# Tile 1's output blocks moved from tile 3's stage to tile 2's, with the slots they hold

## The chip, the cores and the metric

The kernel runs on the 8 cores of one Trainium2 chip. Each core works on its own two sequences and nothing is exchanged. The metric is device time in microseconds of the slowest core, the median of several runs. In a core, TensorE (PE) multiplies, VectorE (DVE), ScalarE (ACT) and GpSimd (POOL) do the work on elements, and SyncE (SP) issues most of the DMAs. Engines run their own instruction streams in order and meet at semaphores.

## The reference

One residual block on `x` (16, 2048, 1024), cut to what matters here:

```python
h = rmsnorm(x) * (1 + scale) + shift              # scale, shift, gate from c @ w_ada
z = h @ w_in                                      # sc_b, sc_c, sc_v, sc_g, rg_v, rg_g, m_a, m_b
u   = causal_dwconv3(sc_c * sc_v)
y_a = (sc_b * u * silu(sc_g)) @ sc_w_out          # mixer A, width 1024
v   = causal_dwconv4(rg_v)
y_b = (rg_lru(v) * silu(rg_g)) @ rg_w_out         # mixer B, width 1280, recurrence over time
merged = sigmoid(m_a + b0) * y_a + sigmoid(m_b + b1) * y_b
x = rmsnorm_final(x + gate * (merged @ w_out))
```

## The kernel before

A core's 4096 rows are cut into 8 tiles of 512 rows (`TT`), numbered 0 to 7. `program()` writes one list of items, and PE walks it in that order. An item is a letter, a block number and a tile; below, R8@2 is item R, block 8, of tile 2. P: normalise 128 rows of `x`. T: transpose them into `hT`. R: two groups of recurrence inputs (`rv`, `rg`). G: the small gate products. A and B: two groups each of mixer A (`zc`, `zv`; `zg`, `zb`). Z: merge gates. Y: the two mixers' output projections, whose results POOL's `merge` adds into `merged`. L: load 128 rows of `x` for the residual. O: output block, 128 rows of `merged @ w_out`, two groups of 8 matmuls. An R, A, B, Z or O item is 16 matmuls of 128x512 and a Y item 18. Each group fills one of 8 PSUM banks, taken in turn, and `fresh()` waits until the bank's last reader is done.

Items of neighbouring tiles are interleaved by strings: `PAIR` (tiles 0 and 1), `THIRD` (tile 2's R, G, A, B, with tile 3's P and T), `FOURTH` and `MIXR` (tile i's R and G with tile i-1's Z and Y), and `MIXA`. The order of the other engines' work is written out by hand: `ORDERS` has one letter for each step of ACT, DVE, POOL and SP, and `in_turn` hands each letter its next item. So an engine that waits holds all that stands behind it.

An O item after PE: DVE multiplies each of the two groups by the gate (`t1_gate`), POOL adds `x` in two halves (`t1_add_half`, for tiles 0 and 1), ACT squares and sums (`o_square`), DVE and POOL make the inverse root (`o_mean`, `o_rstd`), DVE scales (`o_norm`), and SP stores 512 KB (`store`). Tile 1 is special: its merged result lies in ring slot 3 (`MERGED_1`), its mixer-A product in slot 4 (`PA_1`), and after that product is read, slot 4 holds the O items' rows in two halves: O0@1 and O2@1 use one (`r0`), O1@1 and O3@1 the other (`r1`). O2@1's `t1_gate` therefore waits for O0@1's store.

Weights come in pieces of 1 MB (R, A) or 1.06 MB (M, for Z and Y) from a bf16 copy in DRAM (`wsc`), in the order of use, into ring slots 0 to 4. `place_pieces` gives a piece the slot that comes free; `reload` on SP waits for the slot's last user and issues the load. Slots 3 and 4 come back when tile 1's four O items are done:

```python
            if it == ("O", 1, 3):
                after[MERGED_1] = [("oo", 2 * (self.n[it] + 1))]
                after[PA_1] = [("d_out_r0", 32), ("d_out_r1", 32)]
```

Pieces that are read as float32 the first time are cast by POOL's DMA queue and written back (`save`, on SP) for later tiles. Rows of `x` use three buffers in turn (`x_slot`); `load_x` waits until the buffer's last user is done. Tile 3's transposes (`turn`, on SP) wait for P3@3 and for B4@2.

Of the kernel before, what the change touches and what calls it, by code (L numbers as in the profile page):

```python
# [1754 lines left out]
```

## Time and profile before

| | us |
|---|---|
| median of 3 runs | 1443.27 |
| lowest, highest run | 1441.71, 1524.06 |
| profiled execution | 1442.1 |
| its span, slowest core (6) | 1440.6 |
| its eight cores, span | 1431.1 to 1440.6 |

The profiled execution took 1442.1 us, 1.5 us more than the span from the first to the last instruction on core 6. Waits in the profile are read as "idle before, and what ended it". The cores form two groups: 0, 2, 5 and 7 end at 1431 to 1432 us, and 1, 3, 4 and 6 at 1439 to 1441 us.

### The profile page before, as it was taken

What the parts mean: (1) busy time and instruction counts of PE and PEld (TensorE: products, weight loads), DVE (VectorE), ACT (ScalarE), POOL (GpSimd) and SP (SyncE); (2) the same over time, 40 slices, a digit from 0 to 9 for tenths busy, and PEclk for the clock granted to TensorE, in tenths of its full rate; (3) what the DMA queues carried; (4) which work ended last, traced back from release to release, by engine and by line L of the source; (5) the groups of instructions that cost most, each with busy time, mean ns of one, the idle gap of its engine ahead of it and who ended that gap; (6) DMA issues with size and microseconds to landing.
All of it is one profiled execution on the core that took longest, in us unless ns stands there. A gap on an engine that the chain in (4) does not pass through costs nothing.

```text
span 1440.6 us, 23499 instructions; the slowest of 8 cores (1431.1 to 1440.6 us)
## 1 busy us (share of the span) xinstructions
PE 1381.0 (96%) x6416; PEld 631.7 (44%) x6544; DVE 1004.1 (70%) x1476; ACT 859.3 (60%) x1285; POOL 402.5 (28%) x627
## 2 busy tenths in 40 slices
PE   1899999999999999999999999999999999999998
PEld 1444444444444444444444444444444444444443
DVE  2568998763579897786687786876578765777513
ACT  3237678763467868853688437874488735883312
POOL 3334443323345652311123181220022211121011
PEclk9999999999999999999999999999999999999999
DMA  9999999896956446576347784376445764345521
GB/s 201 181 193 228 220 213 202 175 243 191 222 210 198 155 139 223 172 224 193 125 151 192 224 293 150 130 211 213 160 139 187 207 209 152 123 147 171 189 94 73
DMA packets 72312, 263.78 MB, mean 183 GB/s; under 512 B 30196, under 2 KB 30324, under 8 KB 52344
## 3 DMA queue, kind: packets, MB, share of 16 engines
q1 hardware_dynamic: 63224, 227.80, 48.2%
q0 software_dynamic: 8960, 34.47, 16.0%
q8 instruction: 56, 0.92, 0.3%
q14 instruction: 72, 0.59, 0.2%
HBM read 251.11 MB, written 39.33 MB: 202 GB/s over the span
## 4 chain that ended last, share of the span: by engine, by line
PE 85%; DMA 9%; DVE 2%; issue 2%; ACT 1%; POOL 1%; SPq 0%; DVEq 0%; POOLq 0%; ACTq 0%
PE bank L790 57%; PE bank L883 9%; PE bank L897 7%; PE bank L877 7%; DMA ring_s<-wall 3%; DMA wout_s<-x 2%; PE bank L863 2%; PE bank L854 2%; DMA ring_s<-wsc 2%; PE bank L825 1%; DMA wsc<-ring_s 1%; DMA ring_s<-wm 1%; DMA out<-ring_s 1%; DVE vbuf_s L1221 1%; DVE sgb_s L1252 0%
## 5 line engine op out<-in xcount | busy, mean ns | idle before, releaser
L790 PE MATMUL bank<-hT_s,ring_s 128*128 128x512 bf16 x3964 | 889.7, 380 | 10.1 <-DMA ring_s<-wsc 3.5
L790 PEld LDWEIGHTS bank<-hT_s,ring_s 128*128 128x128 bf16 x4048 | 396.0, 98 | 486.1 <-issue 11.1
L1221 DVE SCALAR_TENSOR_TENSOR vbuf_s<-rbuf_s,cst_s,vbuf_s 128x512 f32<-128x512 f32 x240 | 195.9, 816 | 82.2 <-ACT rbuf_s L990 64.1
L883 PE MATMUL bank<-prg_s,ring_s 128*128 128x512 bf16 x600 | 140.6, 379 | 0.5
L1457 POOL TENSOR_TENSOR merged_s<-ubuf_s,gbuf_s 128x512 bf16<-128x512 f32 x56 | 82.4, 1472 | 181.1 <-DVE gbuf_s L1305 166.0
L967 ACT ACTIVATE pbuf_s<-bank 128x512 f32<-128x512 f32 x64 | 37.9, 592 | 148.7 <-PE bank L790 129.2
L1004 ACT ACTIVATE vbuf_s<-bank,cst_s 128x512 f32<-128x512 f32 x80 | 61.9, 774 | 76.2 <-PE bank L790 72.5
L1276 DVE TENSOR_TENSOR_SCAN gx_s<-gx_s,hst_s 128x512 f32<-128x512 f32 x80 | 102.8, 1294 | 0.2
L877 PE MATMUL bank<-pa_s,ring_s 128*128 128x512 bf16 x425 | 101.0, 379 | 0.4
L897 PE MATMUL bank<-wout_s,merged_s 128*128 128x512 bf16 x438 | 99.9, 379 | 0.5
L883 PEld LDWEIGHTS bank<-prg_s,ring_s 128*128 128x128 bf16 x610 | 59.7, 98 | 72.0
L1080 ACT ACTIVATE ubuf_s<-bank,prm_s 128x512 f32<-128x512 f32 x64 | 43.9, 686 | 79.3 <-PE bank L790 79.2
L1297 DVE SCALAR_TENSOR_TENSOR ubuf_s<-ubuf_s,bank 128x512 f32<-128x512 f32 x64 | 43.7, 683 | 58.7 <-PE bank L877 58.3
L1259 DVE SCALAR_TENSOR_TENSOR gx_s<-gx_s,vbuf_s 128x512 f32<-128x512 f32 x80 | 62.8, 790 | 26.6 <-ACT gx_s L1050 26.4
L1266 DVE TENSOR_TENSOR gx_s<-gx_s 128x512 f32<-128x512 f32 x80 | 67.1, 871 | 15.5 <-ACT gx_s L1073 15.0
L1032 ACT ACTIVATE vb_s<-vbuf_s 128x512 bf16<-128x512 f32 x80 | 50.1, 628 | 46.1 <-DVE vbuf_s L1221 44.6
L1172 DVE TENSOR_TENSOR pbuf_s<-bank,pbuf_s 128x512 f32<-128x512 f32 x64 | 43.9, 686 | 43.5 <-PE bank L790 37.2
L1181 DVE SCALAR_TENSOR_TENSOR ubuf_s<-pbuf_s,prm_s,ubuf_s 128x512 f32<-128x512 f32 x64 | 50.6, 790 | 33.5 <-ACT ubuf_s L974 20.0
L1444 POOL COPY hst_s<-gx_s 128x1 f32<-128x1 f32 x80 | 35.8, 448 | 119.4 <-DVE gx_s L1276 118.4
L1041 ACT ACTIVATE gx_s<-bank,prm_s 128x512 f32<-128x512 f32 x80 | 54.8, 686 | 22.8 <-PE bank L863 17.4
L1305 DVE SCALAR_TENSOR_TENSOR gbuf_s<-gbuf_s,bank 128x512 f32<-128x512 f32 x64 | 43.8, 685 | 35.3 <-PE bank L883 34.9
L897 PEld LDWEIGHTS bank<-wout_s,merged_s 128*128 128x128 bf16 x448 | 43.8, 98 | 52.8 <-issue 0.2
(157 smaller groups left out, 1767.1 us busy)
## 6 DMA issues: line engine op xcount, KB each, us to landing
ring_s<-wsc SPq DMA_DIRECT2D x83, 1024.0 KB, 5.9
ring_s<-wsc SPq DMA_DIRECT2D x50, 1088.0 KB, 5.9
xb_s<-x SPq DMA_DIRECT2D x59, 512.0 KB, 5.7
out<-vbuf_s SPq DMA_DIRECT2D x22, 512.0 KB, 6.4
ring_s<-wm POOLq DMA_DIRECT2D x8, 1088.0 KB, 13.7
ring_s<-wall POOLq DMA_DIRECT2D x8, 1024.0 KB, 40.6
wsc<-ring_s SPq DMA_DIRECT2D x8, 1024.0 KB, 15.1
wsc<-ring_s SPq DMA_DIRECT2D x6, 1088.0 KB, 12.2
```

The lines of the kernel that those rows point to most:

```text
L790: ins = e.matmul(bk[:, :], lhsT=ws[:, o:o + 128], rhs=hT[i % 2][:, kc, :], start=(kc == 0), stop=(kc == 7))
L877: ins = e.matmul(bk[:, :], lhsT=ws[:, o:o + 128], rhs=pa_of(i)[:, kc, :], start=(kc == 0), stop=(kc == 7))
L883: ins = e.matmul(bk[:, :], lhsT=ws[:, o:o + 128], rhs=prg[:, i % 2, kc, :], start=(kc == 0), stop=(kc == NRC - 1))
L897: ins = e.matmul(bk[:, :], lhsT=merged_of(i)[:, kc, s * 128:(s + 1) * 128], rhs=wout[:, kc, hh * 512:(hh + 1) * 512], start=(kc == 0), sto ...
L1004: e.activation(out=vbuf[:, n % 4, :], in_=bank_of("rv", n)[:, :], func=AF.Identity, scale=cst[:, C_RGW + 4 * j + 3:C_RGW + 4 * j + 4], bia ...
L1041: e.activation(out=trb[n % NG], in_=bank_of("gr", n)[:, :], func=AF.Tanh, scale=0.5, bias=par(Q_RBA + j)).then_inc(sems["tr_tanh"], 1)
L1181: e.scalar_tensor_tensor(out=ub[:], in0=pb[:, 1:1 + TT], scalar=par(Q_SCW + 3 * j + 1), in1=ub[:], op0=ALU.mult, op1=ALU.add).then_inc(sem ...
L1221: e.scalar_tensor_tensor(out=v_, in0=rb_[:, t:t + TT], scalar=cst[:, C_RGW + 4 * j + t:C_RGW + 4 * j + t + 1], in1=v_, op0=ALU.mult, op1=A ...
L1259: e.scalar_tensor_tensor(out=tib[n % NG], in0=tib[n % NG], scalar=1.0, in1=vbuf[:, n % 4, :], op0=ALU.add, op1=ALU.mult).then_inc(sems["ti ...
L1266: e.tensor_tensor(out=tib[n % NG], in0=tib[n % NG], in1=trb[n % NG], op=ALU.mult).then_inc(sems["ti_root"], 1)
L1276: e.tensor_tensor_scan(out=trb[n % NG], data0=ab[n % NG], data1=tib[n % NG], initial=hst[:, j:j + 1], op0=ALU.mult, op1=ALU.add).then_inc( ...
L1457: e.tensor_tensor(out=merged_of(i)[:, j, :], in0=ubuf[u][:], in1=gbuf[u][:], op=ALU.add).then_inc(sems["merge"], 1)
```

## The change

Before, O0@1 stood in `THIRD` after G1@2, and O1@1 to O3@1 in `FOURTH`, tile 3's R stage. Now all four stand in the first third of `THIRD`, O0@1 behind R2@2, and `FOURTH` is gone: tile 3 uses `MIXR` as later tiles do. Since slots 3 and 4 come back earlier in the list, pieces A4@2 and the piece of R8@2 and R9@2 take them, and nearly every later piece has another slot number with the same kind of condition. The engines' letters follow.

```diff
-THIRD = ("R2 A0 B0 P0 R3 G1 L0@1 O0@1 R4 A1 B1 G2 P1 R5 A2 B2 G3 R6 P2 A3 B3 G4 R7 P3 A4 B4 G5 R8 A5 B5 T0 G6 R9 A6 T1 B6 G7 "
-         "A7 T2 G8 B7 T3 G9")
-FOURTH = ("R0 L1@1 R1 O1@1 L2@1 Z0 L3@1 O2@1 R2 Y0 Z1 O3@1 G0 R3 Y1 G1 R4 Z2 G2 Y2 R5 Z3 G3 R6 Y3 G4 Z4 R7 G5 Y4 R8 Z5 G6 Y5 R9 Z6 G7 P0 P1 Y6 "
-          "G8 Z7 P2 G9 P3 Y7")
+THIRD = ("L0@1 R2 O0@1 A0 L1@1 B0 O1@1 R3 P0 G1 R4 L2@1 O2@1 A1 B1 G2 P1 R5 L3@1 O3@1 A2 B2 G3 R6 P2 A3 B3 G4 R7 P3 A4 B4 G5 "
+         "R8 A5 B5 T0 G6 R9 A6 T1 B6 G7 A7 T2 G8 B7 T3 G9 ")
...
-        add(FOURTH if i == 3 else FOLD if i == FOLDED + 1 else MIXR, i, i - 1, i + 1)
+        add(FOLD if i == FOLDED + 1 else MIXR, i, i - 1, i + 1)
```

The letters in `ORDERS` change only between tile 1's last Z and Y items and tile 3's fourth R; one line of SP's stands for them:

```diff
-        "xxxxc1111sssssxsssrsssrsrsssxxrrsssksxxxbgxtrxrrxxooxsxxororsrrrxxxrroxrrrrtrrrrrxxroorxorrrrrrrrrrxxrrxtrxrxroxroxroxro"
+        "xxxxc1111sssssxsssrsssrsrsssxxrrsssksxxxbgxtrxrrxxooxsoorrsrxrorxxoxrorrxxxorrxrrtrrrrrrrrrrrrrrrrxxrrxtrxrxroxroxroxro"
```

On PE, from the end of Y3@1 on (x16 is one item; the output blocks are the rows that read `wout_s`), before:

```order
L883 MATMUL bank<-prg_s,ring_s 128x512 x10
L790 MATMUL bank<-hT_s,ring_s 128x512 x64
L854 MATMUL bank<-vb_s,wg_s 128x512 x2
L863 MATMUL bank<-cmb_s,wg_s 128x512 x2
L897 MATMUL bank<-wout_s,ring_s 128x512 x16
L790 MATMUL bank<-hT_s,ring_s 128x512 x48
```

and now:

```order
L881 MATMUL bank<-prg_s,ring_s 128x512 x10
L788 MATMUL bank<-hT_s,ring_s 128x512 x16
L895 MATMUL bank<-wout_s,ring_s 128x512 x16
L788 MATMUL bank<-hT_s,ring_s 128x512 x32
L895 MATMUL bank<-wout_s,ring_s 128x512 x16
L788 MATMUL bank<-hT_s,ring_s 128x512 x16
L852 MATMUL bank<-vb_s,wg_s 128x512 x2
L861 MATMUL bank<-cmb_s,wg_s 128x512 x2
L788 MATMUL bank<-hT_s,ring_s 128x512 x16
L895 MATMUL bank<-wout_s,ring_s 128x512 x16
```

One item stands between Y3@1 and the first block, two between that and the second, two and the gate products before the third.

On SP, around tile 1's last Y items (ring1 from `wsc` is the piece of R2@2, ring2 that of A0@2; `gx_s` and `prg_s` hold tile 0's output rows), before:

```order
L1643 DMA out<-gx_s 128x1024 [waits o_norm] x2
L1593 DMA xb1_s<-x 128x1024 [waits o_square]
L1611 DMA wsc<-ring2_s 128x4352 [waits d_cast2]
L1593 DMA xb2_s<-x 128x1024 [waits o_square]
L1593 DMA xb0_s<-x 128x1024 [waits x_norm]
L1643 DMA out<-prg_s 128x1024 [waits o_norm]
L1603 DMA ring1_s<-wsc 128x4096 [waits yb]
L1643 DMA out<-prg_s 128x1024 [waits o_norm]
L1603 DMA ring2_s<-wsc 128x4096 [waits yb,d_save2,d_save5]
```

and now:

```order
L1641 DMA out<-gx_s 128x1024 [waits o_norm] x2
L1591 DMA xb1_s<-x 128x1024 [waits o_square]
L1591 DMA xb2_s<-x 128x1024 [waits o_square]
L1609 DMA wsc<-ring2_s 128x4352 [waits d_cast2]
L1641 DMA out<-prg_s 128x1024 [waits o_norm] x2
L1601 DMA ring1_s<-wsc 128x4096 [waits yb]
L1601 DMA ring2_s<-wsc 128x4096 [waits yb,d_save2,d_save5]
```

One load of `x` has left the list, the save of ring2 stands behind one more load, and both stores stand before the load of ring1.

On SP, where the slots come back, before (ring3 takes the piece of Z2@2 and Y2@2, ring4 that of Z3@2 and Y3@2):

```order
L1643 DMA out<-ring4_s 128x1024 [waits o_norm] x2
L1603 DMA ring3_s<-wsc 128x4352 [waits oo]
L1593 DMA xb1_s<-x 128x1024 [waits o_square]
L1643 DMA out<-ring4_s 128x1024 [waits o_norm]
L1603 DMA ring4_s<-wsc 128x4352 [waits d_out_r0,d_out_r1]
```

and now (ring3 takes A4@2, ring4 the piece of R8@2 and R9@2, ring1 and ring0 behind it A5@2 and A6@2):

```order
L1601 DMA ring3_s<-wsc 128x4096 [waits oo]
L1591 DMA xb1_s<-x 128x1024 [waits x_norm]
L1591 DMA xb2_s<-x 128x1024 [waits o_square]
L1591 DMA xb0_s<-x 128x1024 [waits x_norm]
L1641 DMA out<-ring4_s 128x1024 [waits o_norm]
L1601 DMA ring4_s<-wsc 128x4096 [waits d_out_r0,d_out_r1]
L1601 DMA ring1_s<-wsc 128x4096 [waits zb]
L1591 DMA xb1_s<-x 128x1024 [waits x_norm]
L1601 DMA ring0_s<-wsc 128x4096 [waits zb]
```

The wait for the stores of ring4 now stands in tile 2's stage, ahead of the loads of its last pieces.

## Rows read from the trace of the kernel before

**Rows 1.** The page, busy time and share of the span, core 6.
```profile
PE 1381.0 (96%) x6416; PEld 631.7 (44%) x6544; DVE 1004.1 (70%) x1476; ACT 859.3 (60%) x1285; POOL 402.5 (28%) x627
```

**Rows 2.** All cores: span and mean granted TensorE clock.
```profile
core 1: 1440.3 us, clock 0.991
...
core 3: 1439.5 us, clock 0.995
core 4: 1439.7 us, clock 0.997
...
core 6: 1440.6 us, clock 0.998
```

**Rows 3.** Timeline of PE, core 6: start, duration, line, operands, idle before.
```profile
396.32 3.61 PE L790 MATMUL bank<-hT_s,ring_s 128*128 128x512 bf16 x15 [0.87 <-DMA ring_s<-wsc]
400.16 10.52 PE L790 MATMUL bank<-hT_s,ring_s 128*128 128x512 bf16 x47 [0.23 <-DMA ring_s<-wsc]
...
470.95 10.52 PE L790 MATMUL bank<-hT_s,ring_s 128*128 128x512 bf16 x47
...
491.55 7.07 PE L790 MATMUL bank<-hT_s,ring_s 128*128 128x512 bf16 x31 [0.58 <-ACT hT_s L958]
...
519.60 3.62 PE L897 MATMUL bank<-wout_s,ring_s 128*128 128x512 bf16 x16
...
549.79 5.30 PE L790 MATMUL bank<-hT_s,ring_s 128*128 128x512 bf16 x15 [2.40 <-DMA ring_s<-wsc]
```

**Rows 4.** Waits of PE, cores 1, 3, 4 in turn: total us, times, longest.
```profile
PE bank L790 <- DMA ring_s<-wsc: 2.9, 3, 2.2
...
PE bank L790 <- DMA ring_s<-wsc: 3.0, 3, 1.8
...
PE bank L790 <- DMA ring_s<-wsc: 1.6, 1, 1.6
```

**Rows 5.** Timeline of SP's DMA issues, core 6: start, duration, line.
```profile
371.83 0.64 SPq L1611 DMA_DIRECT2D wsc<-ring_s  x1
377.91 0.82 SPq L1593 DMA_DIRECT2D xb_s<-x  x2
...
379.98 2.18 SPq L1603 DMA_DIRECT2D ring_s<-wsc  x1
382.25 0.54 SPq L1643 DMA_DIRECT2D out<-prg_s  x1
388.29 0.32 SPq L1603 DMA_DIRECT2D ring_s<-wsc  x1
```

**Rows 6.** The chain that ended last, in order of time: start, us, what.
```profile
379.98 16.09 DMA ring_s<-wsc
...
538.91 2.77 DMA out<-ring_s
542.09 7.46 DMA ring_s<-wsc
```

**Rows 7.** Core 6 in a stretch: busy us by engine, clock, DMA share, GB/s.
```profile
372.00:376.00 4.00, 3.95 (x19) 1.84 (x19) 2.86 (x6) 2.44 (x4) 2.85 (x4) 1.00 0.87 123
```

**Rows 8.** The same view, a later stretch of 8 us.
```profile
412.00:420.00 8.00, 7.95 (x37) 3.63 (x37) 7.77 (x10) 7.46 (x11) 3.50 (x3) 1.00 0.38 146
```

**Rows 9.** Groups of DVE instructions, 396 to 500 us: count, busy us, mean ns.
```profile
L1325 DVE TENSOR_TENSOR ring_s<-bank,rowsb_s 128x512 f32<-128x512 f32 x2 | 1.4, 679 | 0.0
L1352 DVE SCALAR_TENSOR_TENSOR ring_s<-ring_s,stat_s,rowsb_s 128x1024 f32<-128x1024 f32 x1 | 1.3, 1276 | 0.0
```

**Rows 10.** Timelines of DVE and POOL, core 6.
```profile
451.47 1.70 DVE L1184 SCALAR_TENSOR_TENSOR ubuf_s<-pbuf_s,prm_s,ubuf_s 128x512 f32<-128x512 f32 x1
476.97 0.68 DVE L1199 TENSOR_TENSOR ubuf_s<-bank,ubuf_s 128x512 f32<-128x512 f32 x1
...
396.81 1.26 POOL L1457 TENSOR_TENSOR ring_s<-ubuf_s,gbuf_s 128x512 bf16<-128x512 f32 x1 [0.21 <-DVE gbuf_s L1305]
451.36 1.26 POOL L1479 TENSOR_TENSOR prg_s<-gx_s,sgb_s 128x512 bf16<-128x512 f32 x1
```

More of the change, by code:

```diff
@@ L93 @@
         "gefvrstievrfsqcwwgvrsvwrstieafbtiwefqvrsabtiwefvrstiecfwqgabvrstiewfabvrstiewfqvrstieabwfxxvrstiewfaqtbeiftiefaqbabxxaba"
-        "babhhhahbhhhhoaobvrswvrsowxabotieaxbxfabvrscwgvrstiewfqvsrcogwtixvrsecfwgtievrfsqcwgtievrsfcwgtievrsfqcwghtivreshcfhwhgh"
-        "htiehfcqhtigeitfesfvrqsvrabwvroswowabtievrfsowtievrfsqabtiwefvrsawbtievrsfqwtiaebfvrstiewfqvrsabtiwexfxvrsawbtiefqtiabix"
+        "babhhhahbhhhhoaobvrswvroswaobtieafbxabvrswcogvrostiwvresfqwxcogtievrfsxwcogtiexvrsfcqwgtievrfscwgtievrfsqcwhghtihvrshhch"
+        "whhegftiecfqtigeiftverfsqvrsabwwvrsawbtievrfswtievrfsqabtiwefvrsawbtievrsfqwtiaebfvrstiewfqvrsabtiwexfxvrsawbtiefqtiabix"
         "txeceffguqcughhhhhhhhcogucogucougcougcugcugvrsvrwsawbvrsawbtievrsfwtievrfsqabtiwefvrsawbtievrsfqwtiabefvrstiewfqvrsabtix"
@@ L105 @@
         "ugbmmzpozugboivsvcscpiugbmmzpozugboivsivsmmpczcugbvszcsooviiycYmmzvsozcyoiYvsipcumbgzmozvsyociYvsyciYmmzvsozicyoYxxvsGcn"
-        "nimmzyoYzGioiHmmzzooyYyxYnxnyYyYyYyYttttONOyNYvsttcvsttOcxnNyOYNixnyxYnyYvscpgubvstictmmzzsvpgcOuibxNsvpncgubivsmmpzzgui"
-        "bvspccgubivsmmpzczguibvspcugbipmuzbmgziistvmmzsztttvcvOsyNYcOcNittvsyYOciNvsmmzyozYciovscivsyYmczmoizovsycYimmzvsozycoiY"
+        "nimmzyoYzGioiHmmzzooyYyxYnxnyYyYyYyYttttONOyNYvsttcvstctONOyNYiyYxnyYvstctpOugbNttvsOicNvsttmczpmOxzugbiNvstctnxnpOguNbi"
+        "xvspnmuzgbcimvszpcgubivsmmpczugbzivspcugbipmuzbgmizivsmmzzsvyccYvscivsycYivsmmzzyoYciovscivsyYmczmoizovsycYimmzvsozycoiY"
         "xxnvsncyiYmmzzooyiixYnxnpgubmmpzuzgbt0otoaTapOgNutbtaTpOgNutbtaTpOuNgbttaTpOuNgbapugbap1ugbavsvsccyYvscivsyYcivsmmzyozYc"
@@ L116 @@
         "1hrrwwwxwwxwxxxxxwxwwwwwukhukhaaukhhaukasrsrwukhhawukasrswrukhhwazukzaswwrsrukhhazukzasrswwrukhhazukzasrsrukhhazukzasrsw"
-        "wrukhzhasrwzsrmszrzmswwrukhazzsrwmsrwwmszrzmxxswrwzmzzzmxmxmmmmlllloowmsrllswrlolxomxxmmsrukhasrllyzsyzrukohasxrukhasruk"
-        "yzyzhsarukhasrukyzyzhsarukhaukhyzayzslrsyzylllrszromollsrmosrzzmsrsrmzzsrmszzmxxsmzzxmxkhkzhzrrkohkohkohkohkkhhsrsrmsrsr"
+        "wrukhzhasrwzsrmszrzmswwrukhazzsrwmsrwwmszrzmxxswrwzmzzzmxmxmmmmlllloowmsrllswrlolommxmsrlluokhallsrosrllyuzokyhzxasrllxu"
+        "okhaxsrukhyzasryuzkhasrukyzhayzsrukhaukhyzayszrsyyzzrmsrsrmsrzzmsrsrmzzsrmszzmxxsmzzxmxkhkzhzrrkohkohkohkohkkhhsrsrmsrsr"
         "msrzzmsrsrmzzsrmszrzxmxsrmzzxmxkhzkzhokhkohkohSSkohSSSkhkShSsSrsrmsrsrmsrzzmsrsrmzzsrmszrzmxxsrmzzmxkxhkzhzokhkhokohkohk"
@@ L123 @@
     "SP": (
-        "xxxxc1111sssssxsssrsssrsrsssxxrrsssksxxxbgxtrxrrxxooxsxxororsrrrxxxrroxrrrrtrrrrrxxroorxorrrrrrrrrrxxrrxtrxrxroxroxroxro"
+        "xxxxc1111sssssxsssrsssrsrsssxxrrsssksxxxbgxtrxrrxxooxxsoorrsrxrorxxoxrorrxxxorrxrrtrrrrrrrrrrrrrrrrxxrrxtrxrxroxroxroxro"
         "rrrrrrrrrrrrxrxrrxtrxrxroxroxroxxxroxrxxrxxrxrrrrrrrrrrxxrrxrxtrrxorxoxroxrorrrrrrrrrrrrrxxrrxxtrrxroxroxroxrorrrrrrrrrr"
```

## The prediction

> **What bounds the kernel now.** I began with the page's busy shares: PE is busy 96% of the span, DVE 70%, ACT 60% [rows 1]. So only a wait of PE's can be won, and the question for every moved step is whether PE waits more or less. A change of 2%, 29 us, is about what a measurement of this kernel can tell from no change; PE's idle time in the whole span is 60 us, nearly all of it before the stages that the diff touches.
>
> Next I read the spans of all cores, since the slowest counts. Cores 1, 3, 4 and 6 end within 1.1 us of each other, at 1439.5 to 1440.6 us [rows 2]. A gain on core 6 alone is therefore worth at most 0.3 us: the gain is what the least helped of the four gets.
>
> Then PE's timeline on core 6 over the stages that the diff touches. It has four breaks there [rows 3]: 0.87 us ahead of R2@2, waiting for its weights; 0.23 us ahead of A0@2, the same; 0.58 us ahead of R0@3, waiting for ACT's last part of tile 3's `hT`; and 2.40 us ahead of Z3@2, waiting for a piece again. After that last wait 15 recorded matmuls take 5.30 us where 15 took 3.61 before [rows 3], so 1.69 us more went at a lower clock. Cores 1, 3 and 4 show the same wait for weights as their longest, 2.2, 1.8 and 1.6 us; core 1 has 0.7 and core 3 has 1.2 us in two others, core 4 none [rows 4].
>
> Why Z3@2 waits is seen in the chain: the last store of tile 1 is issued at 538.91 and takes 2.77 us, and the load into ring slot 4 follows at 542.09 and takes 7.46 [rows 6], to 549.55; PE goes on at 549.79. This is the wait that the moved blocks bear on.
>
> **The change, part by part.**
>
> *Nothing is added to PE.* The four blocks are the same matmuls. An item of 16 takes 3.45 us: three stand in a row of 10.52 us [rows 3].
>
> *The wait for Z3@2 goes.* Its piece now takes slot 1 after Y0@2. Between Y0@2 and Z3@2 stand R2@3, Z1@2, R3@3, Y1@2, R4@3, Z2@2, Y2@2 and R5@3, eight items or at least 27.6 us, against a load of 7.46 us [rows 6]. That leaves 20 us, so it can't come last. Worth 2.2, 1.8, 1.6 us on cores 1, 3, 4, and 2.40 + 1.69 = 4.1 us on core 6.
>
> *The wait for `hT` at R0@3.* Tile 3's transposes still wait for B4@2, but on ACT all parts of `hT` now stand ahead of G7@2's work, not between G7@2's and G8@2's. I take the 0.58 us [rows 3] as gone; it is between 0 and 0.58, and I assume the same for the other cores, whose items are the same.
>
> *The wait at A0@2.* O0@1 now lies between R2@2 and A0@2, 3.45 us that need no weights. The 0.23 us on core 6 [rows 3] goes.
>
> *O0@1 behind R2@2.* It needs the merge of Y3@1. On POOL that ends at 396.81 + 1.26 = 398.07 us [rows 10]; R2@2 starts at 396.32 [rows 3] and ends at 399.8. It is hidden with 1.7 us to spare; if R2@2 started as soon as Y3@1 was done, 0.8 us would be left.
>
> *The load for R2@2: the one place that may get worse.* On SP it now stands behind both stores of tile 0's last rows, and the save of 1.06 MB ahead of them stands behind a load of x that waits for O3@0's square. The save was issued at 371.83, and that load at 377.91 [rows 5], so the save moves back 6.1 us. The load of R2@2's piece was issued at 379.98 and took 16.09 us [rows 6], to 396.07: the queue in front of it is the price, not its own size. The second store was issued at 382.25 [rows 5] and now comes first, 0.5 MB more in front; but one of two loads of x issued at 377.91, also 0.5 MB, is no longer there. These two cancel. What is left is the save's 6.1 us. If the DMA engines, at 0.87 busy while save and cast ran together [rows 7], are filled by the cast alone, the save's lateness costs nothing. If they aren't, at most 123 GB/s x 6.1 us = 0.75 MB [rows 7] is still to do. In the 16.09 us at least 2.6 MB passed (two loads of x, a store, the piece), some 160 GB/s, so 0.75 MB is 4.6 us. The cost lies between 0 and 4.6 us on top of the present wait; below nothing only if the load of x weighs more than the store, by 0.87 us at most. I take 1.0, near the low end, because the queue of casts is busy up to there on its own.
>
> *DVE and POOL.* For O1@1 to O3@1, DVE's work is 6 x 0.68 + 3 x 1.28 = 7.9 us [rows 9], and PE's 3 x 3.45 = 10.4 us. It moves into a stretch where DVE is busy 7.77 of 8 us [rows 8]. DVE runs behind PE there: B5@2's last bank is read until 476.97 + 0.68 = 477.65 [rows 10]. The same bank is next filled by B6@2's second group. R9@2, A6@2 and B6@2 start at 470.95 [rows 3], so that group starts at 470.95 + 6.9 + 1.7 = 479.6: DVE has 1.9 us to spare. Taken alone, 7.9 us in 10.4 makes the lag smaller by 2.5. But POOL's six adds move too, some 1.26 us each by a merge of the same width [rows 10], and DVE slows beside POOL: an operation of DVE that began at 451.47, just after POOL's at 451.36, took 1.70 us and ended 0.55 us after POOL's did [rows 10]. If all six held DVE up in full, 7.9 + 7.6 = 15.5 us would stand in 10.4, and the lag would grow by 5.1. With half of it, 11.7 in 10.4, it grows by 1.3, under the 1.9. I take half, so nothing on PE.
>
> The Trainium skill (SBUF — State Buffer, Who interferes with whom) says that a DVE instruction with two SBUF inputs and a GpSimd instruction that reads SBUF take turns, each holding a shared port for its whole length. The row at 451.47 agrees. By that rule alone, with DVE nearly always busy, the full 7.6 us would be near, and PE would lose 5.1 - 1.9 = 3.2 us; it is the second rival.
>
> *O2@1's and O3@1's gate step.* They wait on DVE for the stores of O0@1 and O1@1, and DVE's whole queue stands behind. Between O0@1 and O2@1 stand five items, between O1@1 and O3@1 six, at least 17 us. O3@1's own chain from its last matmul at 519.60 + 3.45 = 523.05 [rows 3] to its landed store at 541.68 [rows 6] was 18.6 us with such a wait in it; the store alone takes 2.8 us there [rows 6]. I count nothing.
>
> **The sum**, on each core's span: core 1: 1440.3 - 2.2 - 0.6 + 1.0 = 1438.5; core 3: 1439.5 - 1.8 - 0.6 + 1.0 = 1438.1; core 4: 1439.7 - 1.6 - 0.6 + 1.0 = 1438.5; core 6: 1440.6 - 4.1 - 0.6 - 0.2 + 1.0 = 1436.7. The slowest is 1438.5, 2.1 us less than 1440.6. With 1.5 us around the span the profiled execution would take 1440.0; it stood 1.2 us below the median of 1443.27, which less 2.1 is 1441.2. I say 1440.6.
>
> **The rivals.**
>
> *The load of R2@2's piece comes late.* At the upper end of its price, 4.6 us and not 1.0, all four cores lose 3.6 us more: 1444.2 us, slower than before by about 1. It decides the sign from 3.1 us on. For it: the load is the chain's own piece now, with PE already waiting [rows 3, 6]. Against it: busy DMA engines lose no time by another order.
>
> *DVE falls behind.* The place is B3@2 to B6@2, the price every microsecond of added lag beyond 1.9. At the upper end PE loses 3.2 us on every core: 1443.8. It needs 4.0 us of added lag to undo the gain. For it: DVE's 7.77 of 8 [rows 8]. Against it: the steps of the blocks are set between DVE's others, so half or more of POOL's adds should meet steps that read a bank.
>
> *The wait moves to slot 4.* The piece of R8@2 now waits for O3@1's store, with the loads of A5@2 to A7@2, one of x and tile 3's transposes behind it on SP. With R2@2 at 397.3, O3@1 ends twelve items and two gate products (0.9 us each) later, 397.3 + 41.4 + 1.8 = 440.5. Add the 18.6 us of its chain and 7.46 for the load [rows 6]: 466.6. R8@2 comes eight items and three gate products after O3@1, 440.5 + 27.6 + 2.6 = 470.7. It is early by 4.1 us. If the chain takes 22.7 us or more it is late; at 25 us PE loses 2.3, and the gain is gone: 1442.9. The change would then not do what it says, but exchange one such wait for another.
>
> **How the numbers follow.** The forecast, a gain of 1 to 4 us, gets 0.55; the late load 0.2; DVE 0.15; slot 4 0.1. Two of the three runs before lie 1.6 us apart, 1441.71 and 1443.27. The low end is 1437.0: the load costs nothing, and the run is like the lowest. The high end, 1445.0, takes in the first two rivals. None of the cases reaches 2%: faster by over 2% gets 0.005, within 2% 0.98, slower 0.015, for a wait that I haven't seen.
>
> **What would show it.** After the change PE's timeline should have no wait for weights between R0@3 and tile 3's first A item, on any core, and no lower clock there. Ahead of R2@2 a wait for the ring of 1 to 3 us should stand on core 6. PE should have no wait for DVE or ACT between R2@2 and R0@3. In SP's list the load into slot 4 should land before 470. Cores 0, 2, 5 and 7 should change by under 1 us. I am wrong if a break of over 3 us shows ahead of R2@2, if PE waits for a bank in B3@2 to B6@2, or if the four slow cores are slow for reasons of their opening that vary by more than my 2.1 us.

## The result and the profile after

| | before | after |
|---|---|---|
| median, us | 1442.49 (6 runs) | 1454.09 (6 runs) |
| lowest run | 1440.3 | 1453.06 |
| profiled execution | 1442.1 | 1454.11 |
| its span, slowest core | 1440.6 (core 6) | 1452.5 (core 2) |

The ratio after/before is 1.0079, 95% interval 1.0069 to 1.009: slower by 11.6 us between the medians, where a gain of 1 to 4 us had been forecast. The forecast was 1440.6 and its range ended at 1445.0. Here and below, medians are of all runs, while ratios leave out runs in which one half of the chip had a lower granted clock, and of e9's trace, where that was cores 4 to 7, only cores 0 to 3 are used. In the changed kernel every line number is two lower: L881 is the L883 of before, L788 the L790, L1477 the L1479.

The page gives nearly the same busy shares for core 2 as [rows 1] does for core 6, so they don't say where 11.6 us went:

```profile
PE 1389.5 (96%) x6544; PEld 631.5 (43%) x6544; DVE 999.3 (69%) x1476; ACT 859.3 (59%) x1285; POOL 400.2 (28%) x627
```

All cores are longer, not only the slowest four of [rows 2]:

```profile
core 0: 1447.4 us, clock 0.985
core 1: 1451.3 us, clock 0.995
core 2: 1452.5 us, clock 0.986
...
core 5: 1444.9 us, clock 0.987
core 6: 1450.5 us, clock 0.985
```

PE's timeline on core 2 over the moved stages, the view of [rows 3] (start, duration, what ran, idle before it in brackets):

```profile
398.37 3.61 PE L788 MATMUL bank<-hT_s,ring_s 128*128 128x512 bf16 x16 [1.27 <-DMA ring_s<-wsc]
...
493.40 3.61 PE L788 MATMUL bank<-hT_s,ring_s 128*128 128x512 bf16 x16 [1.70 <-DVE gbuf_s L1189]
500.81 1.89 PE L788 MATMUL bank<-hT_s,ring_s 128*128 128x512 bf16 x8 [1.20 <-DVE sgb_s L1250]
504.66 3.61 PE L788 MATMUL bank<-hT_s,ring_s 128*128 128x512 bf16 x16 [1.11 <-DVE gbuf_s L1189]
...
508.55 0.59 PE L861 MATMUL bank<-vb_s,wg_s 128*128 128x512 bf16 x2
508.98 10.52 PE L788 MATMUL bank<-hT_s,ring_s 128*128 128x512 bf16 x48
519.34 1.89 PE L875 MATMUL bank<-pa_s,ring_s 128*128 128x512 bf16 x8
528.79 3.75 PE L881 MATMUL bank<-prg_s,ring_s 128*128 128x512 bf16 x10 [7.56 <-POOL prg_s L1477]
```

The waits for weights at Z3@2 and for `hT` at R0@3 are gone, as forecast. Two new things are larger. At 528.79 PE waits 7.56 us ahead of Y0@2's second group, for a product of POOL; the same row stands on all eight cores. Around 490 to 505 it waits three times for a bank that DVE has not read yet (these three stand on every core, and four cores have two or three shorter ones near 460 to 475). Summed between 430 and 508 us, waits of PE on DVE are 3.99, 5.56, 5.20, 3.98, 4.73, 3.98, 5.01 and 3.99 us on cores 0 to 7, a mean of 4.6; before had no wait of PE on DVE there.

The product at 528 is `prg_mul` of G9@2, the last of tile 2's recurrence. Y0@2's second group multiplies it, so `project` waits for it. The chain that ended last runs through it on core 2 (start, us, what):

```profile
518.73 1.28 ACT L1071
522.15 0.74 DVE gx_s L1264 x2
523.36 1.28 DVE gx_s L1274
524.84 1.02 POOL prg_s L1477
526.83 1.72 POOL prg_s L1477
528.79 3.75 PE bank L881 x10
```

In the kernel before the same steps were covered. On core 6 there, PE's last gate product, the blocks, Y0@2's two groups, and POOL's product:

```profile
490.38 0.59 PE L863 MATMUL bank<-vb_s,wg_s 128*128 128x512 bf16 x2
...
498.45 3.62 PE L897 MATMUL bank<-wout_s,ring_s 128*128 128x512 bf16 x16
...
505.36 3.62 PE L897 MATMUL bank<-wout_s,ring_s 128*128 128x512 bf16 x15
...
512.26 1.89 PE L877 MATMUL bank<-pa_s,ring_s 128*128 128x512 bf16 x8
513.99 2.32 PE L883 MATMUL bank<-prg_s,ring_s 128*128 128x512 bf16 x10
```

```profile
510.16 1.27 POOL L1479 TENSOR_TENSOR prg_s<-gx_s,sgb_s 128x512 bf16<-128x512 f32 x1 [0.23 <-DVE gx_s L1276]
```

From the end of G9@2's gate products on PE (490.97) to the end of its product on POOL (511.43) were 20.5 us before; after, 509.14 to 528.55, 19.4 us. So the chain did not get longer. What PE had to do meanwhile got shorter: before, R0, R1, O1, Z0, O2, R2 and Y0's first group, to 513.99, which left 2.6 us to spare; now R0, R1, Z0 and the first group. O1@1, O2@1 and the R2@3 that `FOURTH` set ahead of Y0@2 are gone from there, 3 x 3.45 = 10.4 us of cover. 10.4 less 2.6 is 7.8 against the 7.56 measured. (Three small terms make up the rest: the chain is 1.05 us shorter, the wait of 0.58 us ahead of R0@3 is no longer part of the cover, and 0.24 us pass from the product's end to PE's start.)

The wait costs more than itself. The ten matmuls behind it take 3.75 us here and 3.85 to 4.43 on the other cores, a mean of 4.25, where ten took 2.32 before; and the 32 matmuls after those take 7.27 to 7.91 us on five cores and 7.07, as elsewhere, on three. Core 2 in three stretches (busy us by engine, PEclk, DMA share, GB/s):

```profile
524.00:528.00 4.00, 0.00 (x0) 0.00 (x0) 3.88 (x5) 2.10 (x4) 3.16 (x2) 0.61 0.00 0
528.00:532.00 4.00, 3.21 (x9) 1.17 (x10) 3.02 (x5) 0.63 (x1) 1.44 (x4) 0.54 0.01 4
532.00:536.00 4.00, 4.00 (x20) 1.81 (x19) 0.70 (x2) 1.27 (x2) 1.33 (x2) 1.00 0.49 157
```

The granted clock is 0.61 and 0.54 of 2.4 GHz where PE stands idle and just after, near the lower of its two levels (1.2 GHz), and 1.00 from 532 on.

**The account.** All idle times of PE between 388 and 600 us sum to a mean of 1.96 us over the cores before and 12.42 after: +10.5. The lower clock adds 1.93 in the ten matmuls and 0.35 in the 32 behind them, less the 1.69 that core 6 alone had before (0.2 in the mean). That is 12.5 us. Measured from the start of Y3@1's last group to the end of the span, the mean of the eight cores goes from 1043.7 to 1056.8, by 13.1. 0.6 us of it is left over.

This last measure leaves out the opening, and that matters: Y3@1's last group starts between 388.85 and 396.13 us on the eight cores before, between 389.43 and 394.77 after, and not on the same cores late. It is called "the rest from Y3@1" below.

### The profile page after: what moved, and what is told of

Its sections match the earlier page's. It is cut to its first block, busy times and chain, and to the rows that moved or that the text cites. A ratio compares the mean times of both kernels' runs of the same rounds, so it can differ in the third digit from the quotient of the medians.

```text
span 1452.5 us, 23626 instructions; the slowest of 8 cores (1444.9 to 1452.5 us)
## 1 busy us (share of the span) xinstructions
PE 1389.5 (96%) x6544; PEld 631.5 (43%) x6544; DVE 999.3 (69%) x1476; ACT 859.3 (59%) x1285; POOL 400.2 (28%) x627
## 4 chain that ended last, share of the span: by engine, by line
PE 82%; DMA 9%; DVE 4%; issue 2%; ACT 1%; POOL 1%; DVEq 0%; POOLq 0%; ACTq 0%; SPq 0%
PE bank L788 54%; PE bank L881 9%; PE bank L895 7%; PE bank L875 7%; DMA rowsb_s<-wall 3%; DMA prg_s<-wall 3%; PE bank L861 2%; PE bank L852 2%; DMA ring_s<-wsc 1%; PE bank L823 1%; DMA ring_s<-wm 1%; DVE vbuf_s L1219 1%; DMA wsc<-rowsb_s 1%; DMA xb_s<-x 1%; DVE gx_s L1257 0%
## 5 line engine op out<-in xcount | busy, mean ns | idle before, releaser
L788 PE MATMUL bank<-hT_s,ring_s 128*128 128x512 bf16 x4048 | 893.9, 379 | 8.8 <-DVE gbuf_s L1189 3.4
L788 PEld LDWEIGHTS bank<-hT_s,ring_s 128*128 128x128 bf16 x4048 | 395.4, 98 | 488.7 <-issue 13.7
L1219 DVE SCALAR_TENSOR_TENSOR vbuf_s<-rbuf_s,cst_s,vbuf_s 128x512 f32<-128x512 f32 x240 | 189.6, 790 | 90.4 <-ACT rbuf_s L988 72.6
L881 PE MATMUL bank<-prg_s,ring_s 128*128 128x512 bf16 x610 | 143.0, 382 | 7.6 <-POOL prg_s L1477 7.6
L881 PEld LDWEIGHTS bank<-prg_s,ring_s 128*128 128x128 bf16 x610 | 59.9, 98 | 80.9 <-issue 10.0
```

The costliest lines, as they stand in the source:

```text
L788: ins = e.matmul(bk[:, :], lhsT=ws[:, o:o + 128], rhs=hT[i % 2][:, kc, :], start=(kc == 0), stop=(kc == 7))
L881: ins = e.matmul(bk[:, :], lhsT=ws[:, o:o + 128], rhs=prg[:, i % 2, kc, :], start=(kc == 0), stop=(kc == NRC - 1))
L1219: e.scalar_tensor_tensor(out=v_, in0=rb_[:, t:t + TT], scalar=cst[:, C_RGW + 4 * j + t:C_RGW + 4 * j + t + 1], in1=v_, op0=ALU.mult, op1=A ...
```

## The experiments

"Bank waits" are PE's waits on DVE or ACT between 430 and 508 us. The kernel before was measured again beside each group of runs, so its median differs: 1443.03 for e1 to e4, 1443.21 for e5 to e8, 1446.34 for e9 and e10, 1442.59 for e11 and e12.

| kernel | ratio to before, 95% interval | rest from Y3@1, mean us | bank waits, mean us | wait at Y0@2, us |
|---|---|---|---|---|
| before | 1 | 1043.7 | 0.6 (`hT`) | 0 |
| after | 1.0079 (1.0069 to 1.009) | 1056.8 | 4.6 | 7.56 |
| e1, after, Y0@2 later | 1.0026 (1.0014 to 1.0038) | 1048.8 | 4.3 | 0.7 |
| e2, before, Y0@2 sooner | 1.0066 (1.0046 to 1.0086) | 1053.5 | 0.6 (`hT`) | 4.4 |
| e3, two blocks moved | 1.0068 (1.0043 to 1.0092) | 1054.1 | 3.9 | 0 |
| e4, after, POOL's adds small | 1.0066 (1.0045 to 1.0088) | 1053.3 | 1.6 | 7.56 |
| e9, e1 and DVE's part small | 1.0012 (1.0002 to 1.0022) | 1046.2 (cores 0 to 3) | 2.1 (cores 0 to 3) | 0.7 |
| e12, e1 and both small | 0.9999 (0.9989 to 1.0009) | 1044.8 | 0.7 | 0.7 |

**e1: is it Y0@2's cover?** After's kernel, with tile 3's stage begun in another order; `merge` of Y0@2 and its two DVE products move back by as much.

```diff
+MIX3 = ("R0 R1 Z0 R2 Z1 Y0 G0 "
+        "R3 Y1 G1 R4 ... P3 Y7")
-        add(FOLD if i == FOLDED + 1 else MIXR, i, i - 1, i + 1)
+        add(MIX3 if i == 3 else FOLD if i == FOLDED + 1 else MIXR, i, i - 1, i + 1)
```

> The changed kernel, with Y0@2 (and its steps on DVE and POOL) two items later: tile 3's stage begins R0 R1 Z0 R2 Z1 Y0 instead of R0 R1 Z0 Y0 R2 Z1. Theory 1 (the three output blocks were PE's cover for the chain from G9@2 to the last product of tile 2, which Y0@2's second group needs; the changed kernel waits 7.6 us there on every core and then runs 3 to 9 matmuls at the lower clock): 6.9 us more cover, so the wait falls from 7.6 to about 0.7 us and the clock stays up; about 1445.5 us. Theory 2 (DVE is simply behind, and whatever PE does it meets that lag): the wait moves to the next thing that DVE or POOL owes, the time stays within 2 us of 1454.

Measured 1445.89 against 1443.03. PE's timeline, core 0:

```profile
486.71 3.61 PE L790 MATMUL bank<-hT_s,ring_s 128*128 128x512 bf16 x16 [1.69 <-DVE gbuf_s L1191]
...
522.11 2.32 PE L883 MATMUL bank<-prg_s,ring_s 128*128 128x512 bf16 x10 [0.67 <-POOL prg_s L1479]
...
528.63 1.89 PE L790 MATMUL bank<-hT_s,ring_s 128*128 128x512 bf16 x8 [1.31 <-DVE sgb_s L1252]
```

Two items of cover more, and 7.56 us became 0.67, the ten matmuls take 2.32 again, and the rest from Y3@1 falls by 8.0 us. That shows the first cause and its price. The bank waits stay, and a new one of 1.31 us stands at R3@3.

**e2: the same cause put into the kernel before.** One item is moved in `FOURTH`, and DVE's letters for it with it; nothing of the change itself is made.

```diff
-FOURTH = ("R0 L1@1 R1 O1@1 L2@1 Z0 L3@1 O2@1 R2 Y0 Z1 O3@1 G0 ...
+FOURTH = ("R0 L1@1 R1 O1@1 L2@1 Z0 Y0 L3@1 O2@1 R2 Z1 O3@1 G0 ...
```

> The kernel before, with nothing of tile 2's stage touched; only Y0@2 stands right behind Z0@2, ahead of O2@1 and R2@3, so that 6.9 us of its cover is gone. Theory 1: G9@2's product was done at 511.4 us and Y0@2's second group would now start at about 507.1, so a wait of about 4.3 us appears there on POOL's product, with perhaps 1 to 2 us of lower clock behind it: about 1447 to 1448 us. Theory 2 (the loss comes from DVE's and POOL's load in tile 2's stage): no wait, about 1442.

Measured 1451.75 against 1443.03, more than expected. Core 0:

```profile
511.94 3.70 PE L883 MATMUL bank<-prg_s,ring_s 128*128 128x512 bf16 x10 [4.43 <-POOL prg_s L1479]
...
558.18 5.30 PE L790 MATMUL bank<-hT_s,ring_s 128*128 128x512 bf16 x15 [3.82 <-DMA ring_s<-wsc]
```

Two items of cover less, 6.9 us, against 2.6 to spare: 4.3 expected from that, 4.43 found, on all eight cores. The rest of the miss is the second row: the wait for weights at Z3@2 grew from none to 3.82 on this core and from 1.0 to 3.0 in the mean. In DVE's new order O1@1's last scaling stands behind both of Y0@2's products and not between them, so it too waited for the held group: its store was issued at 528.24 and not at 517.27, and DVE's gate step of O3@1, which writes where that store reads, waited for it:

```profile
536.79 1.29 DVE L1325 TENSOR_TENSOR ring_s<-bank,rowsb_s 128x512 f32<-128x512 f32 x2 [4.41 <-DMA out<-ring_s]
```

So 4.43 us and the lower clock behind it are the price of the cover; the rest of e2's 9.8 us on "the rest from Y3@1" is mostly this second wait and the clock behind it.

**e3: two blocks moved, two left.** O0@1 and O1@1 as after, O2@1 and O3@1 among R0@3 and R1@3.

```diff
+THIRD = ("L0@1 R2 O0@1 A0 L1@1 B0 O1@1 R3 P0 G1 R4 A1 B1 G2 ...
+MIX3 = ("R0 L2@1 O2@1 R1 L3@1 O3@1 Z0 R2 Y0 Z1 G0 "
```

> O0@1 and O1@1 early as in the changed kernel, O2@1 and O3@1 in tile 3's stage behind R0 and R1, and Y0@2 behind R2@3 (R0 O2 R1 O3 Z0 R2 Y0 Z1). Cover between G9@2 and Y0@2's second group is as long as before. Theory 1: no wait at Y0@2; the bank waits in B4@2 to B7@2 (4.0 to 5.6 us in the changed kernel) at least halve, since only two of three blocks' work has left DVE's full stretch; no wait for weights at Z3@2, unless the piece that now waits for O3@1's store is late at Z2@2 (it has 27 us). About 1439 to 1442 us. Theory 2: as the changed kernel less one half of its bank waits, 1451.

Measured 1451.25. No wait at Y0@2; the bank waits are those of after (1.64, 1.20, 1.11 on core 0), and a piece behind O3@1's store is late for Z2@2:

```profile
544.06 6.43 PE L790 MATMUL bank<-hT_s,ring_s 128*128 128x512 bf16 x16 [4.07 <-DMA ring_s<-wsc]
```

This is the exchange that the third rival spoke of, in another kernel. The time lies near the 1451 of the second theory, but by luck: the bank waits did not halve, they are 3.9 us in the mean against 4.6, and the rest came from Z2@2 (1.9 to 4.1 us) and from two waits of 1.5 and 1.3 us near 527 and 530. So O1@1 alone, beside the O0@1 that stood in this stage before too, with the new order of the other steps, is enough for nearly the full bank waits; the other two blocks add 0.6 us.

**e4: POOL's residual adds of tile 1 on 16 of 512 columns**, in after's kernel; the other columns of tile 1's rows get no `x`.

```diff
+            if it[1] == 1:
+                c = slice(hh * 512, hh * 512 + 16)
             e.tensor_tensor(out=t1[:, c], in0=t1[:, c], in1=x_of(x)[:, c], op=ALU.add)...
```

> The changed kernel; POOL's residual adds for tile 1's four blocks work on 16 of 512 columns, so most of that residual is left out. Theory of the shared reads (POOL's moved adds hold DVE up): six to eight adds of 1.3 us shrink to about 0.1, the bank waits in B4@2 to B7@2 fall from 4.0 us to under 1, and the wait at Y0@2 shrinks a little too: 1449 to 1451 us. Theory of DVE's own 7.9 us (the adds don't matter): the bank waits stay within 1 us of 4.0, and the time within 1.5 us of 1454.

Measured 1452.31, 1.0066. The wait at Y0@2 is unchanged, the mean of the bank waits falls from 4.6 to 1.6 us (0.5 to 3.7 on single cores): more than the theory of DVE's own work allowed, less than the "under 1" of the other. On core 0 the first nearly went and two stayed; on core 4 one of 0.60 is all:

```profile
485.95 3.61 PE L788 MATMUL bank<-hT_s,ring_s 128*128 128x512 bf16 x16 [0.19 <-DVE gbuf_s L1189]
493.35 1.89 PE L788 MATMUL bank<-hT_s,ring_s 128*128 128x512 bf16 x7 [1.20 <-DVE sgb_s L1250]
```

**e5 to e8: is it the order of tile 2's own last steps?** In e1's kernel DVE's, ACT's and POOL's steps from A4@2 on were put back into the order of before (e5), DVE's alone (e7), ACT's alone (e8); e6 is e5 with Y0@2 one item later still. Of DVE's letters:

```diff
-        "xvspnmuzgbcimvszpcgubivsmmpczugbzivspcugbipmuzbgmizivsmmzzsvccvsyYcivsycYivsmmzzyoYciovscivsyYmczmoizovsycYimmzvsozycoiY"
+        "xvspnmuzgbcimvszpcgubivsmmpzczguibvspcugbipmuzbmgziivsmmzzsvccvsyYcivsycYivsmmzzyoYciovscivsyYmczmoizovsycYimmzvsozycoiY"
```

> As the kernel with Y0@2 two items later, and from G4@2, R8@2, A4@2, B4@2 on the steps of DVE, ACT and POOL for tile 2 stand in the order of the kernel before (on ACT the parts of tile 3's hT spread behind B5@2's gate and between later steps, on DVE B5@2's gate step ahead of A5@2's taps). Theory of the order (the three bank waits of 1.7, 1.2 and 1.1 us ahead of B6@2, in A7@2 and ahead of B7@2, which stay the same with two or four early blocks, come from the hand-written order of these steps): they fall to under 1 us in sum, about 1442 us. Theory of DVE's load (the waits are a backlog): they stay within 1 us of 4.0, about 1445.5 us.

> As the one before in this call, with Y0@2 behind G0@3 as well: 0.9 us more cover on PE. The 0.7 us wait at Y0@2's second group goes; by the cover theory 0.7 us less than that kernel, by either theory nothing else moves.

> Y0@2 two items later, and only DVE's steps in the order of before. If the order of DVE alone makes the bank waits (B5@2's gate step stands behind A5@2's taps, which wait for POOL): the 1.7 us ahead of B6@2 goes, the 1.2 and 1.1 us may stay; about 1444 us. If it is ACT's order: all three stay.

> Y0@2 two items later, and only ACT's steps in the order of before. If ACT's order makes the bank waits (eight parts of hT, 0.8 us each, now stand ahead of G6@2's exponentials and B6@2's gate): the 1.2 and 1.1 us go, about 1443 us. If it is DVE's: all three stay, 1445.5 us.

Medians 1445.59, 1449.65, 1445.27 and 1445.07; ratios 1.0017, 1.0043, 1.0015 and 1.0014 with about 0.001 to either side (0.0016 for e6); the rest from Y3@1 is 1049.2, 1051.8, 1048.4 and 1049.2, against e1's 1048.8. In e5, core 0:

```profile
492.48 1.89 PE L790 MATMUL bank<-hT_s,ring_s 128*128 128x512 bf16 x8 [2.62 <-DVE ubuf_s L1199]
500.12 3.61 PE L790 MATMUL bank<-hT_s,ring_s 128*128 128x512 bf16 x16 [0.58 <-DVE gbuf_s L1191]
506.24 17.43 PE L790 MATMUL bank<-hT_s,ring_s 128*128 128x512 bf16 x78 [1.64 <-ACT hT_s L958]
```

2.62 + 0.58 + 1.64 stands where 1.69 + 1.19 + 1.11 stood, beside three of 1.4 us together near 460 to 472. The mean of the bank waits is 4.3 in e1, 4.3 in e5, 3.1 in e7 and 5.8 in e8; what e7 takes off comes back in part at Y0@2, 1.33 us for 0.67. All idle times of PE from 388 to 600 us are 6.4 in e1 and 5.8, 5.8 and 6.9 in e5, e7 and e8. So the waits change place and engine, and the order of these last steps alone is worth 0.6 us at most, not the 3 that its theory asked for. e6, expected to lose only its 0.7 us wait, was slower: it has no wait at Y0@2 but one of 3.06 us for ACT's `vb` copy ahead of G0@3's products.

**e9 and e12: DVE's own work, then both.** e9 is e1 with DVE's gate products and last scaling of tile 1's blocks on 16 columns; e12 is e9 with e4's edit as well. The rest of tile 1's output is not computed in them. The work of O0@1 is made small too, though that block stood in this stage before the change as well: 10.6 us of DVE's work goes, where the change had brought 7.9 in.

```diff
-            c = slice(hh * 512, (hh + 1) * 512)
+            c = slice(hh * 512, (hh + 1) * 512 if i != 1 else hh * 512 + 16)
...
+            if it[1] == 1:
+                halves = (slice(0, 16),)
             for part in halves:
```

> The kernel with Y0@2 two items later, and in it DVE's gate products and last scaling of tile 1's output blocks on 16 columns each (so tile 1's output rows are not computed in the rest of their columns; POOL's residual adds stay whole). It takes about 9 us of DVE's 10.6 out of the stretch. Theory (DVE's own work fills the stretch, POOL's adds are the smaller part): PE's bank waits on DVE in A7@2 to B7@2, 1.69, 1.19 and 1.11 us, sum to 0.5 or less, and the time is 4 us below that of the kernel with Y0@2 later: 1442. Rival (POOL's adds on the shared port make the delay): half or more of the 4.0 us stays, 1444 or above. Rival (the waits come from tile 2's own order, as they would with no output block near): all of it stays, 1445.5.

> The kernel with Y0@2 two items later, and in it DVE's gate products and last scaling of tile 1's output blocks and POOL's residual adds all on 16 columns (so tile 1's output rows are not computed in the rest of their columns). With DVE's part small alone the bank waits between 430 and 503 us came to 2.3, 3.4, 1.5 and 1.1 us on cores 0 to 3, against 4.0, 4.8, 3.7 and 4.0 with all of it. Theory (DVE's work and POOL's adds of the blocks are together the whole cause): under 0.5 us is left on every core and the ratio to before is 0.998 to 0.999. Rival (the rest is in the order of tile 2's own steps): 1.1 to 3 us stays, as with DVE's part alone, and the ratio is 1.000 to 1.001.

e9 measured 1447.88 against 1446.34, e12 1442.70 against 1442.59. PE's waits in that stretch on core 3, in e9 and then in e12:

```profile
494.94 3.61 PE L790 MATMUL bank<-hT_s,ring_s 128*128 128x512 bf16 x16 [1.10 <-DVE gbuf_s L1191]
```

```profile
495.07 3.61 PE L790 MATMUL bank<-hT_s,ring_s 128*128 128x512 bf16 x16 [0.27 <-DVE gbuf_s L1191]
```

Bank waits go from 4.4 (e1, the same four cores) to 2.1 with DVE's part small, and from 4.3 to 0.7 (all cores) with both. e9 bore out neither of its two theories in full: half stayed, as its first rival said. e12 left 0.7 and not under 0.5, with 1.1 on cores 0 and 5 and 1.8 on core 6, and the ratio fell by 0.0027 to 0.9999, 3.9 us, though not to the 0.998 to 0.999 expected. So without the blocks' work on DVE and POOL nearly all of the bank waits are gone, and it takes both parts: with e4's edit 2.9 of 4.6 us went, with e9's about half. That does not show the blocks as the only cause: O0@1's share was there before without a wait, other steps moved with them, and e3 has nearly the full waits with two of the four. What e12 doesn't give back is e1's own 0.7 and 1.3 us at Y0@2 and R3@3.

**e10 and e11: can the gain be had without the losses?** Before's kernel, its last three blocks sooner, but O1@1 and O2@1 still between G9@2 and Y0@2 and none of them in tile 2's full stretch.

```diff
-         "A7 T2 G8 B7 T3 G9")
-FOURTH = ("R0 L1@1 R1 O1@1 L2@1 Z0 L3@1 O2@1 R2 Y0 Z1 O3@1 G0 R3 ...
+         "A7 T2 G8 B7 T3 G9 L1@1 O1@1 ")
+FOURTH = ("R0 R1 L2@1 O2@1 Z0 R2 Y0 L3@1 O3@1 Z1 G0 R3 ...
```

> The kernel before, with O1@1 moved from behind R1@3 to behind G9@2, O2@1 behind R1@3 and O3@1 from behind Z1@2 to behind Y0@2. Between G9@2 and Y0@2 there are still six items, so its product needs no wait; DVE's full stretch gets none of the blocks. Theory: the wait for hT at R0@3 goes (0.58), the wait at Z3@2 gets one item less (3.45 us) and goes on all cores (1.6 to 2.4), no wait for POOL's product appears at Y0@2: 1440 to 1441.5, ratio 0.998 to 0.999. Rival: O1@1's gate steps ahead of G8@2's and G9@2's steps on DVE make their product late by 1.4 us and more, and Y0@2 waits though the number of items is the same: 1443 to 1445. Rival (the waits of this size never set the slowest core's time): 1443, ratio 1.000.

e10: 1449.9 against 1446.34, 1.0027 (1.0015 to 1.0038). PE waits at Y0@2 with the same six items of cover; PE and POOL on core 2:

```profile
521.02 3.89 PE L883 MATMUL bank<-prg_s,ring_s 128*128 128x512 bf16 x10 [5.09 <-POOL prg_s L1479]
```

```profile
516.64 0.55 POOL L1523 TENSOR_TENSOR stat_s<-stat_s,mhalf_s 128x1 f32<-128x1 f32 x1 [3.38 <-DVE stat_s L1343]
517.16 1.26 POOL L1479 TENSOR_TENSOR prg_s<-gx_s,sgb_s 128x512 bf16<-128x512 f32 x1
...
519.50 1.26 POOL L1479 TENSOR_TENSOR prg_s<-gx_s,sgb_s 128x512 bf16<-128x512 f32 x1
```

The two products are G8@2's and G9@2's. A root of one column stood ahead of both in POOL's order, and POOL waited 3.38 us for its operand; DVE's scan for G8@2's product had ended at 511.44, that for G9@2's at 513.28. e11 sets that letter behind the products, and ACT's square of O1@1 behind G9@2's roots; ACT's line:

```diff
-        "htiehfcqhtigeitfesfvroqsvrabwovrswwabotievrfswtievrfsqabtiwefvrsawbtievrsfqwtiaebfvrstiewfqvrsabtiwexfxvrsawbtiefqtiabix"
+        "htiehfcqhtigeitfesfvrqsvroabwovrswwabotievrfswtievrfsqabtiwefvrsawbtievrsfqwtiaebfvrstiewfqvrsabtiwexfxvrsawbtiefqtiabix"
```

> The kernel before with its last three output blocks of tile 1 sooner, as in the run before this one, but with two single steps set later: ACT's square of O1@1 behind G9@2's roots (it stood ahead of them and ACT waited 1.55 us there) and POOL's root of O1@1 behind G9@2's product (it stood ahead of G8@2's and G9@2's products and POOL waited 3.38 us there for DVE). Theory (those two steps alone made the product late): the 5.1 us wait at Y0@2 goes, none or under 0.5 us is left; no wait at R0@3 and Z3@2: ratio 0.998 to 0.999. Rival (the gate steps ahead of G8@2's work on DVE are what counts): 1.4 us or more stays, ratio 1.000 to 1.001. In either case it is faster than the unmended one (1.0027).

e11: 1444.26 against 1442.59, 1.001 (1.0 to 1.0019). The wait at Y0@2 is gone and the one for `hT` too, but core 6 has three others:

```profile
520.50 3.61 PE L897 MATMUL bank<-wout_s,ring_s 128*128 128x512 bf16 x16 [1.10 <-DVE ring_s L1325]
...
528.89 0.59 PE L854 MATMUL bank<-vb_s,wg_s 128*128 128x512 bf16 x2 [1.31 <-DVE sgb_s L1252]
...
543.37 3.61 PE L790 MATMUL bank<-hT_s,ring_s 128*128 128x512 bf16 x16 [1.80 <-DMA ring_s<-wsc]
```

The theory of the two steps held, the gain did not come: all idle times of PE between 388 and 600 us are 4.5 us in the mean, against 2.0 before. None of these kernels beats the one before.

## Why the prediction was wrong

**What held.** The wait for weights at Z3@2 went on all four cores, and those of 0.58 and 0.23 us with it; no piece was late, so the third rival did not happen. The load of R2@2's piece was issued at 382.08 behind both stores and took 16.03 us (16.09 in [rows 6]); PE waited 1.27 us for it on core 2, 1.09 on core 6 and not on the others, within the 1 to 3 us named for core 6. As a price it was less than the 1.0 us put into the sum: the wait ahead of R2@2, in the mean of the cores, went from 0.19 to 0.30 us. O0@1 needed no cover that it didn't have.

**The step that failed first: "Nothing is added to PE."** It counted matmuls and not what they covered. The part on the change priced each place that the blocks went to, and no place that they left. `FOURTH` differs from `MIXR` in more than the blocks: Y0@2 stands behind R2@3 in the one and behind Z0@2 in the other. The order of PE shows 10.4 us less between G9@2 and Y0@2's second group, and the timeline before showed POOL's product ending 2.6 us ahead of that group. Both were to be had: 7.8 us on each core, plus the lower clock behind it. e1 and e2 show this from both sides. It alone turns 1440.6 into about 1450.

**The second: DVE and POOL, taken at nothing on PE, with 3.2 us as the upper end.** It was 4.6 in the mean and 5.6 at most. This is the second rival, to which I gave 0.15; it cost more than its stated price, and the sign named for it, a bank wait in B3@2 to B6@2, stands in the trace (1.70 us ahead of B6@2). Three parts of that estimate were off. It looked at B3@2 to B6@2; waits came in A7@2 and ahead of B7@2 too. It counted DVE's own 7.9 us as a gain of 2.5, set half of POOL's adds against it, and put the remainder under DVE's 1.9 us to spare; e4 shows the adds worth 2.9 us of waits, and e9 DVE's own part 2.3. And it left work out: the normalising of P1@3 and P2@3 moved into the stretch too, which I did not count. Before, on core 6, the two ran ahead of Y3@1's end; after, on core 2, at 448 and 450:

```profile
392.43 0.75 DVE L1138 TENSOR_SCALAR merged_s<-xb_s,stat_s 128x1024 bf16<-128x1024 f32 x1 [0.80 <-POOL stat_s L1407]
394.71 0.76 DVE L1138 TENSOR_SCALAR merged_s<-xb_s,stat_s 128x1024 bf16<-128x1024 f32 x1
```

```profile
448.01 1.07 DVE L1136 TENSOR_SCALAR merged_s<-xb_s,stat_s 128x1024 bf16<-128x1024 f32 x1
450.82 0.75 DVE L1136 TENSOR_SCALAR merged_s<-xb_s,stat_s 128x1024 bf16<-128x1024 f32 x1 [1.68 <-POOL stat_s L1405]
```

Whether this part matters was not tried alone; e12 keeps it and has 0.7 us left. How the 4.6 us divide between the blocks, this and the new order of steps stays open. Of how DVE and POOL meet, the same seven operations of DVE, `ti_mul`, took 681 ns each over tile 2's stage before (core 6) and 1136 after (core 2) (count, busy us, mean ns):

```profile
L1259 DVE SCALAR_TENSOR_TENSOR gx_s<-gx_s,vbuf_s 128x512 f32<-128x512 f32 x7 | 4.8, 681 | 0.0
```

```profile
L1257 DVE SCALAR_TENSOR_TENSOR gx_s<-gx_s,vbuf_s 128x512 f32<-128x512 f32 x7 | 8.0, 1136 | 0.3 <-ACT gx_s L1048 0.3
```

They have two operands in SBUF. One of them began just after a product of POOL's and ended at 507.15, 0.55 us after it:

```profile
505.40 1.75 DVE L1257 SCALAR_TENSOR_TENSOR gx_s<-gx_s,vbuf_s 128x512 f32<-128x512 f32 x1 [0.28 <-ACT gx_s L1048]
```

```profile
505.33 1.27 POOL L1464 TENSOR_TENSOR pa_s<-ubuf_s,gbuf_s 128x512 bf16<-128x512 f32 x1 [1.09 <-DVE ubuf_s L1197]
```

By the Trainium skill (SBUF — State Buffer, Who interferes with whom) such a pair takes turns on a shared port, each for its whole length; the rows agree. But this slowing is not the moved adds' doing. The product that it met is tile 2's own `pa_mul`, and the seven still take 1139 ns with all of the blocks' work small (e12, core 0) and 838 with the old order of tile 2's last steps (e5, core 0): the order makes it, and in e12 it stands beside only 0.7 us of bank waits. What the moved adds hold up is seen elsewhere: with them small, DVE's ten `cmb` copies take a mean of 420 ns and not 623 (e4 and after, core 2, 396 to 508 us). Another group went the other way, the 24 steps of `v_taps`, from a mean of 976 ns to 834, so it is a question of which steps meet POOL's. The measured waits lie above what I had worked out from that rule, 3.2 us: DVE's own share was no gain.

**The reading of the cores.** I took cores 1, 3, 4 and 6 of [rows 2] as slow by nature. Of their 8 us over the others, 5 come from the opening: Y3@1's last group started at 394.19, 395.16, 396.13 and 393.12 on them, against 388.85 to 390.25 on the rest. From there on the two groups are 1.3 to 5.7 us apart, and the opening falls on other cores in the next execution. The waits of [rows 4] were real, but which core is the slowest is decided by the opening as well, so 2.1 us on the slowest of those four was no sure gain for the slowest of all.

**The range and the chances.** Within 2% had 0.98, and it is within 2%. The range missed by 9 us: it was made of the ends of the costs that I had listed, and held nothing for one not listed, apart from the 0.015.

## What to carry to other kernels

When work is moved on the engine that sets the time, price the place it leaves as well as the place it goes to. For each wait that passes unseen today, find the releaser's end and the waiting instruction's start in the trace: the difference is what may be taken away, here 2.6 us, of which the change took 10.4. Between engines that run a handwritten order, list every step whose place changes, not only those the change is named after, and don't net two loads against a slack in a stretch where the engine is nearly always busy (here 7.77 of 8 us).
